# Two-layer hybrid decoder: y behind the output projection's sums, two norm blocks on ScalarE, layer 1's first steps inside the down projections

## The chip, the cores and the metric

The program runs on the 8 cores of one Trainium2 chip. Each core computes one of the 8 sequences of the batch by itself; the cores exchange nothing. The metric is the device time of the slowest core in microseconds (us), lower is better.

## The reference, cut to what matters

```python
D_MODEL, BATCH, SEQ, DEPTH, D_FF = 1024, 8, 2048, 2, 2816
for l in range(DEPTH):
    shift1, scale1, gate1, shift2, scale2, gate2 = split(silu(c) @ ada_w[l] + ada_b[l], 6)
    h = rms_norm(x, norm1_g) * (1 + scale1) + shift1
    u_pool, r_q, r_k, r_v, r_g, g_q, g_k, g_v, g_a, g_g = split(h @ w_in[l])
    # A: causal pooling, windows 2/4/8/16, per-group linear
    # B: chunkwise retention, 4 heads, rotary q/k, per-head rms norm, silu(r_g)
    # C: chunked gated linear attention, 4 heads, decay from (g_a @ gla_wa2 + gla_ba),
    #    per-head rms norm, silu(g_g)
    x = x + gate1 * (concat(A, B, C) @ w_out[l])
    h = rms_norm(x, norm2_g) * (1 + scale2) + shift2
    a, g = split(causal_depthwise_conv(h @ w_up[l], width=3))
    x = x + gate2 * ((silu(g) * a) @ w_down[l])
return rms_norm(x, final_g)
```

## The kernel before

x stays in SBUF as X, channels on partitions, in 8 blocks ("duos") of 256 tokens. Weights are loaded from DRAM as they are used; the float32 ones that become bfloat16 go through POOL's queue, plain copies through SyncE's (SP). All engines run programs written out by hand, in a fixed order, with semaphores between them: `p_` counts what PE has done, `v_` VectorE (DVE), `a_` ScalarE (ACT), `g_` GpSimd (POOL), `d_` a transfer. An engine that waits holds everything behind it in its program.

**Start.** 16 blocks of ada_w (the modulation of layer 0) are loaded and multiplied, then w_in. `pe_begin` (L694) runs chunk 0's projections row by row as w_in lands.

**Mixer**, per layer. A chunk is 128 tokens, 16 chunks; `pe_iter`, `dve_iter`, `act_iter` and `pool_iter` (L767, L1411, L1119, L546) are one step t of a software pipeline, t = -4 to 17. Step t finishes chunk t (scores `L780`, mask, state, outputs, head norm, product with the gates) and does the input projections of chunk c = t+1 (`pe_proj`, L745: eight matmuls for each group of up to 384 columns; q/k of the retention into bank 5, v into 2 and 3, u into 6, q/k of the gated attention into 4, the gates r_g and g_g last). From t = 2 on, half of the output projection of duo (t-2)//2 is done in each step, in two parts b = 0 and 1 (`pe_wo`, L754, PSUM banks 4 and 5). VectorE adds each part to X (`dve_wo`, L1403, two instructions, counter v_x). At the end of step t VectorE makes y (L1453, both operands in SBUF) from the normed outputs (y1, L1449), PE transposes y (L907), VectorE copies it to yT. `pool_gate` (L540 to L544) splits the gate logs for PE's running sums `pe_cs` (L761). In steps 0 to 10 of layer 0 PE also takes in three more ada_w blocks a step (`pe_mod`, L669; loaded by POOL, L482, into a ring of three). The norm of the duo two ahead runs beside this: squares on ACT, sums on POOL (`pool_sqs`), `1/rms` on ACT (`act_rstd`), product on POOL (L560 and L590, 2048 elements), scale and shift on VectorE (`dve_h`, L1408).

W_out's rows for group A and C are scaled by ScalarE (L1193) from staging buffers `wst` (two), into which SP loads them; the other rows come by POOL (L509). Scaling is done in steps -1, 0 and 1.

At the end of the mixer (t = 13 to 15) the second norm of duos 0 to 3 is made (`pe_n2` L740, `act_n2rs`, `pool_n2` L530). Its scale and shift is done by POOL for duos 0 and 1 (L535) and by VectorE for duos 2 and 3 (`dve_n2`, L1394, eight instructions each), in steps 15 and 16.

**FFN**, per layer, two halves (hf) of 1024 tokens; r = 2*layer + hf. For each of 22 blocks j: w_up (a ring of three, `pool_wu`), 32 matmuls (L957), convolution on ACT and DVE (L1254, L1507, L1508), silu, product on POOL (L621). Then eight `w_down` blocks m (`pool_wd`, a ring of three) with 44 matmuls each (L977). Two or three of them are asked for ahead of the j loop. In r = 1 POOL loads layer 1's w_in between the downs, and the first norms of layer 1 (steps -4, -3) are put between them; PE goes to step -2 after the last down and VectorE's last sum. The last FFN half (r = 3, `pe_down_last`, L1009) has five more w_down buffers, asked for after the last up projection; squares, sums and scales of the final norm run between its groups (`act_final`, `pe_final` L1047, `dve_final` L1535).

## Time and profile before

| | before |
|---|---|
| time, us | median 1583.3, lowest 1581.91 |
| the profiled execution, us | 1580.11 |
| its span, slowest core (4) | 1578.7 |
| spans of the eight cores | 1569.9 to 1578.7 |
| PE / DVE / ACT / POOL busy | 93% / 63% / 52% / 51% |
| mean granted clock, all cores | 0.991 to 0.995 |
| DMA | 148.6 MB, mean 94 GB/s |

The page gives busy times of each engine, the queries list waits, instructions in order of time, and loads with the time from issue to landing ("L754 <- DVE arena L1403" reads: the engine sat idle before its instruction of line 754 until VectorE's of line 1403 had finished). Times count from the start of the span. A granted clock of 1.00 is 2.4 GHz, 0.50 is 1.2 GHz.

### The profile page before, as it was taken

The numbers are of one execution on the slowest core, as the hardware profiler recorded it, in microseconds if no ns is written. First come the engines' busy times: TensorE is split into PE (matmuls) and PEld (weight loads), VectorE is DVE, ScalarE is ACT, GpSimd is POOL, SyncE is SP. The second block draws the span as 40 slices with busy tenths as digits, with TensorE's granted clock in tenths as the row PEclk, the third lists the DMA queues.
The fourth block names the chain that finished last, engine by engine and source line by source line (L and its number), as shares of the span: only waits on it lengthen the run. The fifth ranks groups of instructions, "written<-read, shape, count | busy, mean of one in ns | idle before, by whom it ended". The sixth has DMA issues, their size and how long they took to land.

```text
span 1578.7 us, 29815 instructions; the slowest of 8 cores (1569.9 to 1578.7 us)
## 1 busy us (share of the span) xinstructions
PE 1470.6 (93%) x10239; PEld 848.3 (54%) x10239; DVE 994.4 (63%) x1368; ACT 822.6 (52%) x1419; POOL 798.2 (51%) x714
## 2 busy tenths in 40 slices
PE   1479999999999999999997999999999999999998
PEld 0356777764444444444445777776444444444457
DVE  5556776777777327776135677777777632777545
ACT  3375566555666307777126566664554420666432
POOL 3455665575777525777454555556343450434301
PEclk9989999999999999999999999999999999999999
DMA  9973341028776537774871000002644442544262
GB/s 274 185 189 68 72 82 19 2 42 170 157 153 146 99 91 149 152 154 120 142 146 41 2 2 2 2 2 41 106 78 81 72 87 48 107 80 71 47 176 108
DMA packets 40273, 148.60 MB, mean 94 GB/s; under 512 B 5568, under 2 KB 5824, under 8 KB 38208
## 3 DMA queue, kind: packets, MB, share of 16 engines
q0 software_dynamic: 26304, 90.31, 33.7%
q1 hardware_dynamic: 13392, 54.03, 11.0%
q10 hardware_dynamic: 432, 2.36, 0.4%
q8 instruction: 87, 1.43, 0.4%
q14 instruction: 58, 0.48, 0.1%
HBM read 228.58 MB, written 8.39 MB: 150 GB/s over the span
## 4 chain that ended last, share of the span: by engine, by line
PE 80%; DMA 7%; DVE 6%; issue 3%; ACT 3%; POOL 1%; DVEq 0%; SPq 0%; ACTq 0%; POOLq 0%
PE ps L957 36%; PE ps L745 14%; PE ps L977 13%; PE ps L754 6%; PE ps L1036 3%; DMA arena<-ada_w 2%; DMA arena<-w_in 2%; DMA arena<-w_up 2%; DVE arena L1408 1%; PE ps L732 1%; PE ps L907 1%; PE ps L780 1%; PE ps L740 1%; DVE arena L1394 1%; DVE arena L1403 1%
## 5 line engine op out<-in xcount | busy, mean ns | idle before, releaser
L957 PE MATMUL ps<-arena 128*128 128x512 bf16 x2784 | 602.2, 379 | 1.7 <-DVE arena L1508 0.8
L957 PEld LDWEIGHTS ps<-arena 128*128 128x128 bf16 x2784 | 272.1, 98 | 330.7 <-issue 3.5
L621 POOL TENSOR_TENSOR arena<-arena 128x1024 bf16<-128x1024 f32 x88 | 207.2, 2354 | 263.2 <-ACT arena L1262 263.2
L1507 DVE SCALAR_TENSOR_TENSOR arena<-ps,arena 128x1023 f32<-128x1023 f32 x176 | 225.8, 1283 | 147.4 <-ACT arena L1254 147.2
L745 PE MATMUL ps<-arena 128*128 128x384 bf16 (+1 forms) x1736 | 294.7, 322 | 0.4 <-issue 0.2
L1508 DVE SCALAR_TENSOR_TENSOR arena<-ps,arena 128x1022 f32<-128x1022 f32 x176 | 225.6, 1282 | 18.4
L1254 ACT ACTIVATE arena<-ps,arena 128x1022 f32<-128x1022 f32 (+1 forms) x176 | 212.3, 1206 | 0.0
L745 PEld LDWEIGHTS ps<-arena 128*128 128x128 bf16 x1736 | 165.0, 99 | 87.7 <-issue 6.4
L977 PE MATMUL ps<-arena 128*128 128x512 bf16 x924 | 201.0, 379 | 0.6 <-DVE arena L1527 0.6
L1527 DVE SCALAR_TENSOR_TENSOR arena<-ps,arena 128x512 f32<-128x512 f32 (+2 forms) x80 | 50.7, 643 | 210.6 <-PE ps L977 150.2
L977 PEld LDWEIGHTS ps<-arena 128*128 128x128 bf16 x924 | 90.3, 98 | 107.9 <-issue 1.0
L754 PE MATMUL ps<-arena 128*128 128x256 bf16 x1024 | 124.2, 276 | 9.7 <-ACT arena L1193 6.4
L1253 ACT ACTIVATE arena<-ps,arena 128x1 f32<-128x1 f32 x176 | 52.3, 347 | 152.9 <-PE ps L957 152.9
L754 PEld LDWEIGHTS ps<-arena 128*128 128x128 bf16 x1024 | 100.4, 99 | 26.5 <-issue 10.6
L607 POOL TENSOR_TENSOR arena<-arena 128x1024 f32<-128x1024 f32 x48 | 113.1, 2358 | 2.6 <-DVE arena L1394 2.6
L1262 ACT ACTIVATE arena<-arena 128x1024 f32<-128x1024 f32 x88 | 93.0, 1057 | 11.4 <-DVE arena L1508 11.3
L530 POOL TENSOR_TENSOR arena<-arena 128x2048 f32<-128x2048 f32 x16 | 73.7, 4606 | 22.9 <-DVE arena L1394 15.0
L1250 ACT COPY arena<-ps 128x2 f32<-128x2 f32 x88 | 14.3, 162 | 133.8 <-PE ps L957 133.8
L1403 DVE SCALAR_TENSOR_TENSOR arena<-ps,arena 128x256 f32<-128x256 f32 x128 | 55.5, 477 | 34.5 <-PE ps L754 34.5
L499 POOL DMA_DIRECT2D arena<-w_down x32 | 18.0, 566 | 110.4 <-PE ps L977 90.8
L1036 PE MATMUL ps<-arena 128*128 128x128 bf16 (+2 forms) x660 | 69.1, 265 | 2.4 <-DMA arena<-w_down 2.4
L1258 ACT ACTIVATE arena<-arena 128x1024 f32<-128x1024 f32 x48 | 50.7, 1056 | 30.5 <-POOL arena L607 27.9
(191 smaller groups left out, 1901.6 us busy)
## 6 DMA issues: line engine op xcount, KB each, us to landing
arena<-w_up POOLq DMA_DIRECT2D x88, 512.0 KB, 6.1
arena<-ada_t SPq DMA_DIRECT2D x48, 512.0 KB, 4.9
arena<-w_down POOLq DMA_DIRECT2D x32, 704.0 KB, 9.4
arena<-w_in POOLq DMA_DIRECT2D x16, 644.0 KB, 17.8
arena<-ada_w SPq DMA_DIRECT2D x16, 512.0 KB, 15.0
arena<-ada_w POOLq DMA_DIRECT2D x32, 256.0 KB, 6.5
outT<-arena SPq DMA_DIRECT2D x7, 1024.0 KB, 4.0
arena<-xT SPq DMA_DIRECT2D x6, 1024.0 KB, 6.9
```

The source lines that it names most:

```text
L530: g_n2.up(e.tensor_tensor(dst, X[:, du], rstd.unsqueeze(1).broadcast_to([128, KC, 256]), ALU.mult))
L607: g_am.up(e.tensor_tensor(adar[i % 3], adar[i % 3], crow, ALU.mult))
L621: g_act.up(e.tensor_tensor(actb[:, j, :], Y[:, j % 2, 0, :], Y[:, j % 2, 1, :], ALU.mult))
L745: ins = e.matmul(ps[bank][:, 0:c1 - c0], hT[:, c // 2 % 2, k, 128 * (c % 2):128 * (c % 2) + 128], Win[:, k, c0:c1], start=(k == 0), stop=( ...
L754: ins = e.matmul(ps[4 + b][:, 256 * i:256 * i + 256], Wout[:, k, (m0 + i) * 128:(m0 + i + 1) * 128], yT[:, (t - 2) // 2 % 2, k, :], start= ...
L957: ins = e.matmul(pair(u)[:, 512 * tb:512 * tb + 512], wu[:, J % 3, k, 128 * q:128 * q + 128], src[:, k, :], start=(k == 0), stop=(k == KC ...
L977: ins = e.matmul(ps[6 + tb], w[:, j, :], actb[:, j, 512 * tb:512 * tb + 512], start=(j == 0), stop=(j == NJ - 1))
L1036: ins = e.matmul(b[:, 0:w_], w[:, j, :], actb[:, j, c0:c0 + w_], start=(j == 0), stop=(j == NJ - 1))
L1254: a_y.up(e.activation(Y[:, j % 2, q, 2 * hf:1024], pair(u)[:, 2 * hf:1024], AF.Identity, bias=col(("cb", l), ch, 1), scale=c2))
L1262: a_silu.up(e.activation(Y[:, J % 2, 1, :], Y[:, J % 2, 1, :], AF.Silu))
L1507: chain(e, e.scalar_tensor_tensor(Yb[:, 1:1024], P[:, 0:1023], col(("cw", l), 44 + ch, 1), Yb[:, 1:1024], ALU.mult, ALU.add))
L1508: v_conv.up(e.scalar_tensor_tensor(Yb[:, 2:1024], P[:, 0:1022], col(("cw", l), ch, 1), Yb[:, 2:1024], ALU.mult, ALU.add))
```

## The change

What it does, in the order of the program:

1. *Start*: POOL's loads of W_out rows 2 to 4 move from ahead of step -2 to behind step 0, for layer 0; the second part of the constants is smaller (Pprev: 64 columns for 512). `wst` gets a third buffer, and ScalarE scales three blocks in step -1 and two in step 0, none in step 1. ScalarE copies chunk 0's v ahead of the gate input. PE does chunk 1's v projections before the running sum and the transposes of chunk 0; in step 0 chunk 1's gated q/k projection moves from behind u to ahead of the state sums, and in step 1 chunk 2's q/k projection of the retention.
2. *Every step t >= 2*: VectorE's `dve_wo` of part 1 moves ahead of y.
3. *End of the mixer*: duos 2 and 3 of the second norm are scaled by ScalarE (`act_h2`), in step 15; VectorE's two go. SP's load of `crow` then waits for ScalarE's.
4. *FFN*: w_down loads 0 to 2 are asked for at j = 6, 9 and 12 and not ahead of j = 0. In r = 3 block 3 has a buffer outside the region of w_up and h2 and is asked for at j = 15.
5. *Between the layers*: the first norms of layer 1 are done one or two downs earlier (POOL's steps -4, -3 at m = 2, 3; PE's sums at m = 3, 6; VectorE's `dve_h` at m = 4, 6), the gate input inside m = 7, w_in's rows 2 and 3 both at m = 1 and row 7 at m = 5. Layer 1 starts like layer 0 (`pe_begin_again`, `pe_second`): all of chunk 0's projections back to back, then three of chunk 1's, before the scores of chunk 0.
6. *Final norm*: the squares of the first four blocks alternate between two buffers, each made ahead of the Ln of the one before.

The core of the diff:

```diff
@@ sp_program
-                e.wait_ge(a_wo.sem, nn(5 * l + i - 1))
-                d_wst[i % 2].up(... wst[i % 2] ...)
+                e.wait_ge(a_wo.sem, 5 * l + (i - 1 if i > 2 else 0))
+                d_wst[WSB[i]].up(... wst[WSB[i]] ...)      # WSB = (0, 1, 2, 1, 2)
@@ pool_mixer
+            for t in range(-2, 0):                         # l == 1
+                pool_iter(e, l, t)
+        if l == 1:
+            pool_wout(e, l)
...
-        for t in range(-2, 18):
+        for t in range(-2 if l == 0 else 0, 18):
             pool_iter(e, l, t)
+            if l == 0 and t == 0:
+                pool_wout(e, l)
@@ pool_ffn
-            for m in range(2 if hf == 0 else 3):
-                pool_wd(e, r, m)
             for j in range(NJ):
                 J = 22 * r + j
                 if J + 3 < 44 * (l + 1):
                     pool_wu(e, J + 3)
+                if j in (6, 9, 12)[:2 + hf]:
+                    pool_wd(e, r, j // 3 - 2)
+                if r == 3 and j == 15:
+                    pool_wd(e, r, 3)
...
-                    for k in ((0, 1), (2,), (3,), (4,), (5,), (6,), (7,))[m]:
+                    for k in ((0, 1), (2, 3), (4,), (5,), (6,), (7,), ())[m]:
                         pool_win(e, 1, k)
-                if r == 1 and m in (3, 4):
-                    pool_iter(e, 1, m - 7)
+                if r == 1 and m in (2, 3):
+                    pool_iter(e, 1, m - 6)
+                if r == 1 and m == 4:
+                    pool_sqs(e, 9)
+                if r == 1 and m == 5:
+                    pool_n1(e, 9)
@@ pe_mixer, new
+    def pe_begin_again(e):
+        e.wait_ge(d_small.sem, 288); e.wait_ge(a_ga.sem, 9); e.wait_ge(v_conv.sem, 88)
+        p_gl.up(e.matmul(ps[0][:, 0:192], gaT[:, 0:128], wa2b, start=True, stop=True))
+        pe_proj(e, 0, 256, 640, 5, p_qkr)
+        pe_proj(e, 0, 1792, 2176, 3)
+        pe_proj(e, 0, 1408, 1792, 4, p_qkg)
+        e.wait_ge(v_dn.sem, 32)
+        p_gl.up(e.matmul(ps[7][:, 0:192], gaT[:, 128:256], wa2b, start=True, stop=True))
+        pe_cs(e, 16, ps[1], 0)
+        pe_proj(e, 0, 640, 1024, 2, p_v)
+        pe_proj(e, 0, 0, 256, 6, p_u)
+        e.wait_ge(a_e1.sem, 17)
+        pe_proj(e, 0, 1024, 1408, 0, p_gr)
+        e.wait_ge(a_eb.sem, 17)
+        pe_proj(e, 0, 2192, 2576, 1, p_gg)
+
+    def pe_second(e, l):
+        e.wait_ge(v_rb.sem, 16 * l + 1)
+        pe_proj(e, 1, 256, 640, 5, p_qkr)
+        e.wait_ge(a_v.sem, 16 * l + 1)
+        pe_proj(e, 1, 640, 1024, 2)
+        pe_proj(e, 1, 1792, 2176, 3, p_v)
+        if l == 0:
+            e.wait_ge(d_cbt.sem, 16)
+            pe_cs(e, 0, ps[6], 256)
+        pe_tr(e, 16 * l)
+        e.wait_ge(v_tr.sem, 16 * l + 1)
+        pe_cs(e, 16 * l + 1, ps[6], 192)
@@ pe_iter
+        if t == 0:
+            pe_qkg(e, l, t)
+        if t == 1:
+            e.wait_ge(v_h.sem, 8 * l + 2); e.wait_ge(v_rb.sem, n); e.wait_ge(a_ga.sem, 8 * l + 2)
+            pe_proj(e, c, 256, 640, 5, p_qkr)
@@ pe_down
+                    if r == 1 and m == 6 and tb == 0:
+                        e.wait_ge(a_ln.sem, 9)
+                        pe_st(e, 9)
+                    if r == 1 and m == 7 and tb == 0:
+                        e.wait_ge(d_win.sem, 128); e.wait_ge(v_h.sem, 9)
+                        pe_ga(e, 0, ps[5])
@@ act_iter
+        if t == 15:
+            act_h2(e, l, 2)
+            act_h2(e, l, 3)
@@ act_h2, new
+        e.wait_ge(g_n2.sem, 8 * l + du + 1); e.wait_ge(p_gg.sem, 16 * (l + 1)); e.wait_ge(v_der.sem, 2 * l + 2)
+        for k in range(KC):
+            ins = e.activation(h2_of(du)[:, k, :], nxn[du][:, k, :], AF.Identity, bias=modT[...], scale=a12[...])
@@ dve_mixer
-            if t == 15:
-                dve_n2(e, l, 2)
-            if t == 16:
-                dve_n2(e, l, 3)
@@ dve_iter
+        if in_w(t):
+            dve_wo(e, l, t, 1)
         if in_t(t):
             e.wait_ge(v_y1.sem, g + 1); e.wait_ge(a_sgr.sem, g + 1); e.wait_ge(a_sgg.sem, g + 1); e.wait_ge(p_yt.sem, g)
             v_y.up(e.tensor_tensor(ybuf, sqO, sg[:, t % 2], ALU.mult))
-        if in_w(t):
-            dve_wo(e, l, t, 1)
@@ act_final
-        a_osq.up(e.activation(sq2[:, :, 0:w_], X[:, i, :, 0:w_], AF.Square))
+        if i == 0 or i > 3:
+            act_osq(e, i)
+        if i < 3:
+            act_osq(e, i + 1)
```

## Rows read from the trace of the kernel before

**Rows 1.** The page, busy us (share of the span) of each engine.
```profile
PE 1470.6 (93%) x10239; PEld 848.3 (54%) x10239; DVE 994.4 (63%) x1368; ACT 822.6 (52%) x1419; POOL 798.2 (51%) x714
```
**Rows 2.** Waits of PE over the span: us in total, times, longest us.
```profile
PE ps L726 <- DVE arena L1403: 4.0, 7, 0.8
PE ps L669 <- DMA arena<-ada_w: 3.7, 3, 1.8
PE ps L754 <- DVE arena L1403: 3.3, 2, 1.6
PE ps L1036 <- DMA arena<-w_down: 2.4, 1, 2.4
PE ps L1047 <- ACT arena L1268: 2.2, 2, 1.5
```
**Rows 3.** Timeline (start us, us, instruction), layer 0's first steps, 87 to 125 us.
```profile
87.18 0.60 PE L780 MATMUL ps<-arena 128*128 128x256 bf16 x4
...
91.43 1.66 POOL L482 DMA_DIRECT2D arena<-ada_w  x3
...
98.08 0.60 PE L780 MATMUL ps<-arena 128*128 128x256 bf16 x4
...
103.15 0.34 PE L669 MATMUL ps<-arena 128*128 128x1 bf16 x8 [0.94 <-DMA arena<-ada_w]
...
121.63 3.57 PE L754 MATMUL ps<-arena 128*128 128x256 bf16 x16 [3.19 <-ACT arena L1193]
```
**Rows 4.** Timeline, from the last down of r = 1 into layer 1.
```profile
817.73 0.75 DVE L1527 SCALAR_TENSOR_TENSOR arena<-ps,arena 128x512 f32<-128x512 f32 x1 [4.00 <-PE ps L977]
...
833.40 0.60 PE L780 MATMUL ps<-arena 128*128 128x256 bf16 x4
...
841.83 3.63 PE L745 MATMUL ps<-arena 128*128 128x384 bf16 x24
...
850.33 0.60 PE L780 MATMUL ps<-arena 128*128 128x256 bf16 x4
...
866.86 0.60 PE L780 MATMUL ps<-arena 128*128 128x256 bf16 x4
...
870.73 2.91 PE L754 MATMUL ps<-arena 128*128 128x256 bf16 x16 [3.19 <-ACT arena L1193]
...
951.90 1.91 PE L754 MATMUL ps<-arena 128*128 128x256 bf16 x16
```
**Rows 5.** The w_down load issued at 770.57 (its landing), and where PE begins m = 5.
```profile
DMA to landing us min/median/max: 15.7/15.7/15.7
...
788.85 0.27 PE L836 MATMUL ps<-arena 128*128 128x128 bf16 x2
```
**Rows 6.** Timeline, VectorE and POOL at 825 us.
```profile
824.75 4.51 POOL L560 TENSOR_TENSOR arena<-arena 128x2048 f32<-128x2048 f32 x1
...
825.37 4.10 DVE L1439 TENSOR_TENSOR arena<-arena 128x192 bf16<-128x192 f32 x1 [0.24 <-DVE arena L1437]
```
**Rows 7.** Timeline, step 15 of layer 0 (first two rows) and of layer 1.
```profile
344.29 0.96 DVE L1449 TENSOR_TENSOR arena<-ps,arena 128x768 f32<-128x768 f32 x1 [0.91 <-ACT arena L1147]
...
345.92 5.22 POOL L530 TENSOR_TENSOR arena<-arena 128x2048 f32<-128x2048 f32 x1
...
1088.92 0.96 DVE L1449 TENSOR_TENSOR arena<-ps,arena 128x768 f32<-128x768 f32 x1 [0.91 <-ACT arena L1147]
...
1089.59 0.42 ACT L1110 ACTIVATE arena<-arena 128x256 f32<-128x256 f32 x1
...
1090.19 0.96 DVE L1453 TENSOR_TENSOR arena<-arena 128x768 bf16<-128x768 f32 x1 [0.31 <-DVE arena L1449]
...
1090.28 5.24 POOL L530 TENSOR_TENSOR arena<-arena 128x2048 f32<-128x2048 f32 x1
...
1091.07 0.87 DVE L1403 SCALAR_TENSOR_TENSOR arena<-ps,arena 128x256 f32<-128x256 f32 x2
...
1091.40 0.50 PE L907 MATMUL ps<-arena 128*128 128x128 bf16 x6 [1.01 <-DVE arena L1453]
```

More of the change, by code:

```diff
@@ L53 @@
 _o = 0
[L54 removed]
+for _nm, _n in (("ident", 128), ("causal", 128), ("Pcur", 512), ("Pprev", 64), ("Pfirst", 512)):
     CBT[_nm] = (_o, _n); _o += _n
@@ L399, in build, with n_ws @@
     WSC = (0, 1, 5, 6, 7)
+    WSB = (0, 1, 2, 1, 2)
+    def n_ws(l, i):
+        return 16 * ((1, 2, 2)[WSB[i]] * l + (2 if i > 2 else 1))
     FBW = (256, 256, 256, 256, 256, 256, 256, 128)
@@ L503, in pool_mixer @@
             e.wait_ge(p_mod.sem, 16)
+            for i in range(3):
+                pool_mod(e, i)
         else:
             e.wait_ge(p_dn.sem, 32); e.wait_ge(v_dn.sem, 32)
-        for i in range(QN[l], min(QN[l] + 3, QN[l + 1])):
-            pool_mod(e, i)
-        for k in (2, 3, 4):
-            d_wout.up(e.dma_start(out=Wout[:, k, :], in_=w_out[l][k * 128:(k + 1) * 128, :]), 16)
-        if l == 0:
+            for t in range(-2, 0):
+                pool_iter(e, l, t)
+        if l == 1:
+            pool_wout(e, l)
+        else:
             d_cbt.up(e.dma_start(out=cbt[:, 256:NCB], in_=cbt_d[:, 256:NCB]), 16)
@@ L520, in pool_mixer, with pool_wout @@
                     pool_wu(e, 44 * l + j)
+    def pool_wout(e, l):
+        for k in (2, 3, 4):
+            d_wout.up(e.dma_start(out=Wout[:, k, :], in_=w_out[l][k * 128:(k + 1) * 128, :]), 16)
     def pool_n2(e, l, du):
@@ L634, in pool_ffn @@
             for m in range(8):
-                if m + 3 < 8:
+                if m + 3 < 8 and (r < 3 or m > 0):
                     if r < 3:
@@ L689, in pe_mixer @@
         else:
-            e.wait_ge(v_dn.sem, 32)
-        for t in range(0 if l == 0 else -2, 18):
+            pe_begin_again(e)
+        pe_second(e, l)
+        for t in range(18):
             pe_iter(e, l, t)
@@ L765, in pe_cs, with pe_qkg, pe_st @@
         p_cs.up(ins)
+    def pe_qkg(e, l, t):
+        g = 16 * l + t
+        e.wait_ge(v_h.sem, 8 * l + (t + 1) // 2 + 1); e.wait_ge(v_x.sem, n_x(l, t, 0))
+        e.wait_ge(v_qkg.sem, g + 1); e.wait_ge(a_pm.sem, nn(g))
+        pe_proj(e, t + 1, 1408, 1792, 4, p_qkg)
+    def pe_st(e, du):
+        e.wait_ge(g_sqs.sem, du + 1)
+        for b in range(2):
+            ins = e.matmul(S01[:, b, :], onesb, sqs[:, 128 * b:128 * b + 128], start=True, stop=True)
+        p_st.up(ins)
     def pe_iter(e, l, t):
@@ L833, in pe_iter @@
         if st_duo(t - 1) is not None:
-            e.wait_ge(g_sqs.sem, 8 * l + st_duo(t - 1) + 1)
-            for b in range(2):
-                ins = e.matmul(S01[:, b, :], onesb, sqs[:, 128 * b:128 * b + 128], start=True, stop=True)
-            p_st.up(ins)
+            pe_st(e, 8 * l + st_duo(t - 1))
         if in_c(t):
-            if t == -1:
-                e.wait_ge(d_win.sem, 128); e.wait_ge(d_cbt.sem, 16)
             e.wait_ge(v_h.sem, 8 * l + c // 2 + 1)
@@ L953, in pe_up @@
                 if j == 0 and q == 0:
-                    e.wait_ge(v_n2.sem, 6 * l + 4 * hf + 2 * tb)
+                    if hf == 0:
+                        e.wait_ge(a_h2.sem, 2 * (l + 1))
+                    else:
+                        e.wait_ge(v_n2.sem, 4 * l + 2 + 2 * tb)
                 src = h2t if hf == 0 and tb == 0 else h2[tb]
@@ L1046, in pe_final @@
         for k in range(KC):
-            ins = e.matmul(ps[3][:, 0:FBW[i]], onesb, sq2[:, k, 0:FBW[i]], start=(k == 0), stop=(k == KC - 1))
+            ins = e.matmul(ps[3][:, 0:FBW[i]], onesb, osq[i % 2 if i < 4 else 0][:, k, 0:FBW[i]], start=(k == 0), stop=(k == KC - 1))
         p_ost.up(ins)
@@ L1122, in act_iter @@
         n = 16 * l + c
-        if in_c(t) and n != 1:
-            act_gate(e, n, ps[6][:, 256:448] if n == 0 else ps[6][:, 0:192])
+        if in_c(t) and c != 1:
+            act_gate(e, n, ps[6][:, 0:192] if c > 0 else ps[6][:, 256:448] if l == 0 else ps[0][:, 0:192])
+        if l == 1 and c == 0:
+            e.wait_ge(p_dn.sem, 32); e.wait_ge(v_dn.sem, 32)
         if 13 <= t < 16:
@@ L1128, in act_iter @@
             act_n2sq(e, l, 3)
-        if st_duo(t - 1) is not None and n != 0:
+        if st_duo(t - 1) is not None and c != 0:
             act_rstd(e, 8 * l + st_duo(t - 1))
@@ L1462, in dve_iter @@
             v_tr.up(ins)
-        if t == -1:
+        if t == -1 and l == 0:
             dve_h(e, l, 1)
@@ L1494, in dve_ffn @@
                     dve_n2(e, l, 3 + m)
-                if r == 1 and m == 6:
+                if r == 1 and m == 3:
                     e.wait_ge(a_am.sem, 48)
```

153 lines of the change are left out of this document (74 added, 79 removed).

## The prediction

> **What bounds the kernel now.** First the page [rows 1]: PE is busy for 93% of the span, the others for two thirds at most. So an edit pays only where PE stands still or runs at the lower clock. Then the waits of PE [rows 2]: after the start, which waits for loads that this change doesn't touch, some 55 us of idle time are left in 1500, in four places: layer 0's first steps, the end of each mixer, the way from layer 0 to layer 1, and the last downs. The FFN halves and the middle steps of layer 0 have next to none. Last the timelines of these places [rows 3, 4, 6, 7], which show what PE waits for in each, and that after a wait of 3 us its next matmuls take half as long again or more.
>
> **1. Start.** Marks are the scores (L780) of steps 0, 1, 2.
> - Chunk 1's v projections move ahead of the transposes, where PE now waits. Scores 0, now at 87.18 [rows 3], can come earlier by at most these two projections, 2.5 us (24 matmuls take 3.63, [rows 4]); but POOL's gate for chunk 1 doesn't get faster, so I take 1.
> - Step 1 then waits for three ada_w blocks: asked for at 91.43, used up at 103.15 + 0.34, the wait is 3.7 [rows 2, 3]. W_out leaves POOL's queue, which is good for them. But SP no longer stands behind a fourth scaling before it asks for X's block 4: with three buffers it asks right after step -1's scalings, so 1 MB more runs beside these loads. Bounds for the gain when the three are used up: 0 (as late as now), and 5 (no wait: scores 1 at 98.08 - 1, half a microsecond of other work and 1 for the three, against 103.5). I take 1.5, near the low end; the first item's 1 is inside it, as a wait for a load takes it back.
> - Rest of step 1: q/k ahead of u ends a wait for VectorE of half a microsecond, and less runs at the low clock: 1.2 (0 to 2.2).
> - Step 2: the wait of 3.19 for the last scaling goes, since all five are done in step 0 [rows 3]. Sixteen matmuls that took 3.57 take 1.91 elsewhere [rows 3, 4]: 1.7 more, and 0.9 for the short matmuls behind them. 5.8 (3.2 to 5.8).
> Sum 8.5, bounds 3 to 13. A rule of the Trainium skill bears on the second item (DMA: Bandwidth & Descriptors, Queues, rings and completion order): each DMA engine takes its queues in turn, packet by packet, so X's block does slow the ada_w blocks. By it the item stays near its low end; without the sharing it would be near 5.
>
> **2. Sums ahead of y, steps 2 to 14.** The gate input (L726) waits 4.0 us in 7 steps for the sums of part 1 [rows 2]; that goes. y comes later by the pair of sums, 0.87, less the gap of 0.31 in front of y, which they now fill: 0.56 [rows 7]. In steps 2 to 12 the transposes (L907) come after the r_g projection, and in even steps after the gate input, and y is there by then: cost 0 (what hides it is the r_g projection, 1.2 us; without that, 0.56 a step). In steps 13 and 14 VectorE is late, and there 0.2 of slack leaves 0.35 each: four times, 1.4. With part of the 4.0 kept back by other waits: +2.4 (0 to 4).
>
> **3. Step 15 and the end of the mixer.** Here I see a new wait. In rows 7, layer 1: y1 ends at 1089.88. y starts at 1090.19 and POOL's product for duo 3 (L530, 2048 elements) at 1090.28, right after it. Moved behind the sums, y comes up at 1090.7, with POOL already in its instruction. Rows 6 show what then happens: a VectorE instruction with both operands in SBUF (L1439, as y), a quarter of y's size, that came up 0.6 after such a POOL instruction took 4.10, until 0.2 us past POOL's end. POOL's product takes 4.5 when nothing holds it, so y would end at 1090.28 + 4.5 + 0.9 = 1095.7. The transposes, now at 1091.40, come at 1095.7: 4.3 later. In layer 0, y1 ends at 345.25, y would come up at 346.0, POOL's product at 345.92: 0.1 us decides, and I take it as held too. Behind the transposes PE has the last eighth of the output projection and the first up projections, so nothing covers it.
> The Trainium skill (SBUF — State Buffer, Who interferes with whom) says that of two such instructions of VectorE and GpSimd the one that starts first keeps a port pair to its end, and the other is blocked. Rows 6 agree; by the rule the 4.3 is paid in full, and by the unmoved y of rows 7 alone nothing would be seen.
> The other side: VectorE's scaling of duos 2 and 3 goes to ScalarE, idle then. Its 16 instructions at 0.42 for 256 elements [rows 7] are under 7 us. They begin when PE has 8 matmuls of the up projection and the 64 of steps 16 and 17 (8 us at 1.91 for 16) still ahead of the matmul that needs them; so they cost 0, and by what they were later than 8 us if that cover were gone. PE's wait of 1.6 for the sums of step 16 goes, twice [rows 2]. In the FFN's first steps, w_down no longer stands in front of w_up and VectorE starts earlier: 1.0 in layer 0, 0.2 in layer 1. After the new idle time of over 4 us the low clock costs some 2 (rows 3 and 4: 1.7 + 0.9 and 1.0 + 0.6 after waits of 3.19).
> Layer 0: -4.3 - 2.0 + 1.6 + 1.0 = -3.7. Layer 1: -4.3 - 2.0 + 1.6 + 0.2 = -4.5. Together **-8.2**. Where y is not held, a layer gives 1.6 + 1.0 (or 0.2) - 0.5 (y later, as in 2) = +2.1 (or +1.3).
>
> **4. Between the layers.** Now the last down ends at 817.7, and scores 0, 1, 2 are at 833.40, 850.33, 866.86; step 2 then waits 3.19 for a scaling [rows 4]. In the new order PE has work right behind the downs: chunk 0's six full groups and u (6 x 1.2 + 0.9), three groups of chunk 1 (3.6), gate sums and transposes (1.5), and a wait for VectorE's copies of 1.3. That is 15: scores 0 at about 834 with three groups already done. Step 0 then has the work of layer 0's step 0, 98.08 - 87.18 = 10.9 [rows 3], so scores 1 are at 845 (5 earlier). Step 1 takes 15.6 to 16.5: scores 2 at 861 (5.6 earlier). Step 2 saves the 3.19 and the low clock behind it (2.91 against 1.91, and 0.6 more): 4.8. Sum 10.4 + 0.9 = 11.3.
> Against it: POOL's queue. One more w_in load comes ahead of the w_down block of m = 5. It lands at 770.6 + 15.7 = 786.3 now and one load of about 4 us later then, 790; PE is there at 788.9 [rows 5]: a wait of about 1. PE now asks for all of w_in half a block before the last down ends, where it asked behind it; its last load is asked for as late as now, so what it is late would be paid, and I put that at 0 with 2 in the bound. **+10.4**, bounds 7 (a wait for w_in, low clock) and 13.5.
>
> **5. Last downs.** Block 3's wait of 2.4 and the wait of 1.5 for the squares go [rows 2]: block 3 is loaded before the up projections end, and block 4 takes its place in the queue: it lands where block 3 did, one group (5 us) ahead of its use less the 2.4 saved. PE works on without other idle time there. +3.9 (2.4 to 3.9).
>
> **Sum.** 8.5 + 2.4 - 8.2 + 10.4 + 3.9 = 17.0 us less. The profiled execution took 1580.1, so 1563.1; the runs' median is 1583.3 and the lowest 1581.9, some 2.5 above it: **1565**.
>
> **Rivals.**
> - *y is held in one layer only* (layer 0's 0.1 us falls the other way): +5.8, 1560. For it: the narrow margin; against: rows 7 have POOL first.
> - *y is held in neither* (POOL's product comes later than I think, or the port is free): +5.8 more, 1554. For it: only that sums and y1 could come up earlier by 0.4; against: rows 6.
> - *The loads decide* (y held as forecast, the ada_w blocks no earlier, layer 1's w_in late): 4.5 less at the start, 3.4 less between the layers: 1573.
> - *Slower than before: the transposes wait for y in every step.* In odd steps PE's part 1 ends just as y1 does. If y then came 0.7 after PE is ready, in 26 steps, 18.2 are lost, and the 2.4 of part 2: 1565 + 20.6 = 1586. It turns the sign from 0.6 us a step on (17.6 less 2.4, over 26). Against it: the r_g projection between, 1.2 us.
> - *The change doesn't do what it says*: the waits removed come back at the next wait. Then parts 1 and 4 give half: it lies within the loads' case.
>
> **How the numbers follow.** Forecast 0.48, one layer 0.22, neither 0.15, loads 0.10, slower 0.05. The range for 8 in 10: from 1549 (neither held, and part of the upper bounds of 1 and 4) to 1576 (the loads' case and 3 for what else is missed). A measurement of this kernel can tell about 2%, 32 us, from no change: that is 1551. Under it lies only most of "neither" with parts 1 and 4 at their upper bounds, and a little of "one layer": 0.13. Over 1615 nothing that I can price: 0.02. Within 2%: 0.85.
>
> **What would show it.** y (L1453 before) of step 15 over 4 us long, in the timeline of both layers, and a PE wait of over 4 for it; no wait of the wo matmuls for ScalarE at step 2; scores 2 of layer 1 some 43 us behind VectorE's last sum of the downs (now 48.4, [rows 4]); no PE wait for w_down at the end; ada_w waits at step 1 still there. Wrong would be the forecast if step 15's y takes 1 us, or if PE waits for w_in within the last down of r = 1.

## The result, and the profile after

The changed kernel took 1571.9 and 1572.3 us where the kernel before took 1581.9 to 1583.8: a ratio of 0.9925, with a 95% interval of 0.9906 to 0.9945. Run again later, in five rounds on another occasion (run e9 below), it took 1573.9 to 1588.2 in ten executions, the median of which is 1579.8, where the kernel before stood at 1583.8: 0.9978 (0.9960 to 0.9997). Comparisons leave out executions in which one die ran at a lower clock. So the change is worth between 4 and 12 us, and the forecast of 1565 was too low by 7 on the first occasion and by 15 on the second.

The profiled execution (slowest core 2, 1570.7 us). The page's first part, to be read beside [rows 1], and PE's waits beside [rows 2] (us in total, times, longest):

```profile
PE 1466.4 (93%) x10239; PEld 845.5 (54%) x10239; DVE 975.8 (62%) x1336; ACT 838.5 (53%) x1451; POOL 797.4 (51%) x714
```

```profile
PE ps L772 <- ACT arena L1218: 10.3, 4, 3.5
PE ps L801 <- POOL arena L563: 6.1, 3, 3.9
...
PE ps L688 <- DMA arena<-ada_w: 5.3, 3, 3.5
PE ps L1010 <- DMA arena<-w_up: 4.6, 2, 2.6
PE ps L957 <- DVE arena L1528: 2.8, 6, 0.5
...
PE ps L1030 <- DMA arena<-w_down: 1.1, 1, 1.1
```

Every wait that the forecast removed is gone: the one for a scaling (3.19, [rows 3, 4]), the gate input's 4.0, the 3.3 for the sums of step 16, w_down's 2.4 and the squares' 1.5. Others have grown: those of the transposes (L772) for ScalarE's copy of u (10.3 us in four, 3.8 in two before), those for ada_w (5.3 for 3.7) and those for POOL's gate (L801, the longest 3.9 for 2.1). Two for w_up are new (4.6). VectorE has 32 instructions fewer and ScalarE 32 more, the scalings of duos 2 and 3; PE's busy time fell by 4.2 us at the same count of instructions.

The view of spans by core shows what the page of one core can't:

```profile
core 0: 1570.1 us, clock 0.993
core 1: 1565.4 us, clock 0.993
core 2: 1570.7 us, clock 0.994
core 3: 1566.9 us, clock 0.992
core 4: 1564.1 us, clock 0.992
core 5: 1554.6 us, clock 0.995
core 6: 1570.2 us, clock 0.991
core 7: 1558.4 us, clock 0.993
```

All eight do the same work. Before, they ended within 9 us of each other (1569.9 to 1578.7); now within 16. On the mean a core ends 9.8 us earlier (1565.0 for 1574.8), the slowest 8. So each core's timeline has to be read. The table has the lengths of the stages, the median of the eight cores (from PE's timelines: first matmul of the scores, of the up projections, of the downs), and the forecast's gain for each part; "changed again" is the profile of e9.

| stage | before | changed | changed again | forecast's gain, measured |
|---|---|---|---|---|
| start to scores 0 | 87.0 | 87.3 | 87.8 | |
| step 0, layer 0 | 10.9 | 15.1 | 15.1 | |
| step 1 | 19.0 | 21.6 | 21.2 | |
| step 2 | 21.5 | 16.4 | 16.4 | part 1: +8.5, **-1.9** |
| steps 3 to 14, layers 0; 1 | 196.5; 193.2 | 196.7; 192.6 | 196.7; 192.6 | part 2: +2.4, **+0.4** here |
| scores 15 to the first full up projection | 21.4; 21.5 | 19.9; 19.9 | 19.9; 23.1 | part 3: -8.2, **+3.1**, see below |
| up projections of r = 0; r = 1 | 149.7; 152.1 | 150.7; 152.2 | 149.5; 152.8 | (in part 3: +1) **-1.1** |
| downs m = 1 to 7 of r = 1 | 66.8 | 67.6 | 67.6 | |
| from there to scores 0 of layer 1 | 15.5 | 16.7 | 16.7 | |
| steps 0, 1, 2 of layer 1 | 16.9, 16.5, 20.9 | 13.2, 15.9, 15.8 | 13.6, 15.8, 15.8 | part 4: +10.4, **+7.4** |
| last up projection to the end | 94.0 | 90.8 | 90.8 | part 5: +3.9, **+3.2** |

**Step 15.** Two of the sixteen cases (eight cores, two layers) are far from the median: 25.9 us for 19.9 in core 0, layer 0, and 26.5 in core 6, layer 1. Timelines of VectorE and of POOL in layer 0, core 0 and then core 1:

```profile
343.41 0.96 DVE L1522 TENSOR_TENSOR arena<-ps,arena 128x768 f32<-128x768 f32 x1 [0.91 <-ACT arena L1215]
344.28 0.87 DVE L1476 SCALAR_TENSOR_TENSOR arena<-ps,arena 128x256 f32<-128x256 f32 x2
345.07 5.28 DVE L1528 TENSOR_TENSOR arena<-arena 128x768 bf16<-128x768 f32 x1
...
345.05 4.49 POOL L545 TENSOR_TENSOR arena<-arena 128x2048 f32<-128x2048 f32 x1
```

```profile
347.80 0.95 DVE L1528 TENSOR_TENSOR arena<-arena 128x768 bf16<-128x768 f32 x1
...
347.78 5.34 POOL L545 TENSOR_TENSOR arena<-arena 128x2048 f32<-128x2048 f32 x1
```

In both, the two starts lie 0.02 us apart. In core 0 POOL's product runs free (4.49) and y is held for 5.28, until 0.8 behind POOL's end; in core 1 y runs free (0.95) and the product takes 0.85 more. In all sixteen cases the two starts lie within 0.02 us: the forecast's mechanism, its price included, but decided by a tie. Below, a y that takes about 5 us is called held. PE's side of it in core 0:

```profile
350.60 0.80 PE L957 MATMUL ps<-arena 128*128 128x128 bf16 x6 [5.45 <-DVE arena L1528]
```

**The start**, core 2, timeline of PE: the running sum that waits for POOL's gate, the moved k group, the transposes, a full group, the ada_w blocks, transposes, scores 2; then POOL's request:

```profile
86.62 0.64 PE L801 MATMUL ps<-arena 128*128 128x192 bf16 x3 [3.90 <-POOL arena L563]
...
88.78 2.72 PE L785 MATMUL ps<-arena 128*128 128x384 bf16 x8
...
97.36 0.61 PE L772 MATMUL ps<-arena 128*128 128x128 bf16 x8 [3.45 <-ACT arena L1218]
97.80 1.46 PE L785 MATMUL ps<-arena 128*128 128x384 bf16 x8
...
105.47 0.34 PE L688 MATMUL ps<-arena 128*128 128x1 bf16 x8 [3.50 <-DMA arena<-ada_w]
106.66 0.35 PE L688 MATMUL ps<-arena 128*128 128x1 bf16 x8 [0.85 <-DMA arena<-ada_w]
108.00 0.35 PE L688 MATMUL ps<-arena 128*128 128x1 bf16 x8 [0.99 <-DMA arena<-ada_w]
...
120.76 0.61 PE L772 MATMUL ps<-arena 128*128 128x128 bf16 x8 [2.18 <-ACT arena L1218]
124.33 0.60 PE L832 MATMUL ps<-arena 128*128 128x256 bf16 x4
```

```profile
93.26 0.83 POOL L583 TENSOR_TENSOR arena<-arena 128x384 f32<-128x384 f32 x1 [5.94 <-DVE arena L1505]
...
94.79 1.66 POOL L489 DMA_DIRECT2D arena<-ada_w  x3
```

The ada_w blocks are asked for at 94.8, in the kernel before at 91.4 [rows 3], because POOL's R update ahead of them now waits for state matmuls that PE does behind the moved k group. Scores 2 come at 124.3. Over the eight cores their median went from 116.8 to 123.6: steps 0 and 1 take 6.8 us more, and the 5.1 that step 2 saves come behind that.

Waits are the smaller part of what step 0 lost. It grew by 4.2 us, its waits only by 1.3 (from 2.2 to 3.5, medians). In the kernel before, chunk 1's two v groups came behind the transposes, and scores 0 followed them at once. Now these groups run earlier, and PE stands 3.9 us for POOL's gate right in front of scores 0, in every core. Over step 0 the mean granted clock was 1.00 in all eight cores before; now it is 0.69 to 0.83, the median 0.77. The k group behind scores 0 takes 2.72 us where the same eight matmuls take 1.46 at 97.80. PE from 88 to 92 us, in the kernel before (core 4) and in the changed one (core 2); behind the busy time and the number of instructions stand the granted clock, the DMA share and GB/s:

```profile
88.00:92.00 4.00, 3.36 (x54) 1.00 0.85 214
...
88.00:92.00 4.00, 4.00 (x43) 0.50 0.50 132
```

No run took this wait away, so the price of the clock is an estimate from these figures: 4.2 less 1.3, about 2.9 us in step 0.

### The profile page after: what moved, and what is told of

Its sections match the earlier page's. It is cut to its first block, busy times and chain, and to the rows that moved or that the text cites. A ratio compares the mean times of both kernels' runs of the same rounds, so it can differ in the third digit from the quotient of the medians.

```text
span 1570.7 us, 29863 instructions; the slowest of 8 cores (1554.6 to 1570.7 us)
## 1 busy us (share of the span) xinstructions
PE 1466.4 (93%) x10239; PEld 845.5 (54%) x10239; DVE 975.8 (62%) x1336; ACT 838.5 (53%) x1451; POOL 797.4 (51%) x714
## 3 DMA queue, kind: packets, MB, share of 16 engines
q1 hardware_dynamic: 13392, 54.03, 10.3%
## 4 chain that ended last, share of the span: by engine, by line
PE 81%; DMA 5%; DVE 5%; ACT 3%; issue 3%; POOL 1%; SPq 0%; DVEq 0%; ACTq 0%; POOLq 0%
PE ps L1010 35%; PE ps L785 15%; PE ps L1030 12%; PE ps L794 6%; PE ps L1095 4%; DMA arena<-ada_w 2%; DMA arena<-w_up 2%; DMA arena<-w_down 1%; PE ps L957 1%; PE ps L772 1%; PE ps L832 1%; PE ps L780 1%; PE ps L874 1%; PE ps L723 1%; DVE arena L1408 1%
## 5 line engine op out<-in xcount | busy, mean ns | idle before, releaser
L1335 ACT ACTIVATE arena<-arena 128x1024 f32<-128x1024 f32 x88 | 93.0, 1056 | 11.9 <-DVE arena L1581 11.9
L555 POOL TENSOR_TENSOR arena<-arena 128x2048 f32<-128x2048 f32 x16 | 72.4, 4523 | 44.3 <-DVE arena L1528 27.2
L497 POOL DMA_DIRECT2D arena<-w_up x88 | 51.4, 585 | 83.8 <-PE ps L1010 81.0
L545 POOL TENSOR_TENSOR arena<-arena 128x2048 f32<-128x2048 f32 x16 | 74.0, 4627 | 23.0 <-DVE arena L1467 15.0
## 6 DMA issues: line engine op xcount, KB each, us to landing
arena<-ada_w SPq DMA_DIRECT2D x16, 512.0 KB, 14.5
```

Source lines behind the costliest of these rows:

```text
L545: g_n2.up(e.tensor_tensor(dst, X[:, du], rstd.unsqueeze(1).broadcast_to([128, KC, 256]), ALU.mult))
L1335: a_silu.up(e.activation(Y[:, J % 2, 1, :], Y[:, J % 2, 1, :], AF.Silu))
```

## Experiments

Ratios are to the kernel before on the same chip, with 95% intervals. Stage lengths are medians of eight cores unless it says otherwise.

**The tie, decided by a memset** (e2), which makes y a little later:

```diff
+        if t == 15:
+            e.memset(kcol[:, 6:7], 0.0)
         if in_t(t):
             e.wait_ge(v_y1.sem, g + 1); ...      # y
```

> The changed kernel with one VectorE memset of one column ahead of y in step 15, some 0.1 us. In the profile of the changed kernel y of step 15 and POOL's product for duo 3 start within 0.02 us of each other in all 16 cases; in two of them (core 0 in layer 0, core 6 in layer 1) y takes 5.28 us, in fourteen 0.95 while POOL's product takes 5.35 for 4.5. Theory: whichever comes first keeps the way to SBUF and the other is blocked to its end; 0.1 us later y is second everywhere. Then y takes some 5.2 in both layers of all cores, the stage from scores 15 to the first up projection takes 25.9 for 19.9 twice, 12 us for the cores that had none and 6 for cores 0 and 6: the slowest core goes from about 1571 to 1583, and the time to 1583 or so, no better than the kernel before. Rival: the two long ones are accidents of two cores, and a tenth of a microsecond costs a tenth: no change, 1572.

Measured: ratio 1.0004 (0.9975 to 1.0032), executions between 1584 and 1594, their median 1589 (1587 for the kernel before on that chip). y takes 5.27 to 5.29 in all sixteen cases, the stage 26.8 and 26.7 us. One VectorE instruction of 0.06 us costs two times 6.8: the theory, and the rival is out.

The start that the trace gives for y moved by less than 0.01 us in this run (from 1.66 behind y1's start to 1.67), so a recorded start isn't exactly the moment that decides. It is close to it. In the six profiles whose order at this place is that of the changed kernel (the changed kernel twice, e1, e4, e5, e7), y is held in 29 of 96 cases, and the nanoseconds of the trace sort them: POOL's start is 14 to 23 ns ahead of y's in the 29, and between 17 ns ahead and 16 ns behind in the other 67, with three cases on the wrong side of a line at 17 ns. So the way to SBUF seems to go to the one that is first each time, and which one that is differs from core to core by nanoseconds.

**And the other way** (e3), POOL's product behind y:

```diff
         if du < 3:
             e.wait_ge(g_h2.sem, 2 * l + du)
+        elif du == 3:
+            e.wait_ge(v_y.sem, 16 * (l + 1))
```

> The changed kernel with POOL's product for duo 3 waiting until y of step 15 is done (one microsecond later than now). Theory of the port: y is never second, POOL's product takes 4.5 instead of 5.35 and ends where it does now, ScalarE's scaling of duo 3 as well. The stage from scores 15 to the first up projection is 19.9 in both layers of all cores, with no case of 25.9. As the time is that of the slowest core and three cores stand at 1570 (two of them for a long y), the time falls by 1 to 4 us from 1572. Rival: the product is needed earlier, and a wait for it comes at the first up projections of duo 3: 1 us lost in both layers on every core, 1573 to 1574.

Measured: 0.9898 (0.9825 to 0.9971; only two executions stand behind it). No held y in sixteen; the stage is 19.8 to 20.1 on every core; the product starts 1.1 behind y and takes 4.53. The first up loops are not longer (149.5). Timelines, core 3:

```profile
345.50 0.95 DVE L1530 TENSOR_TENSOR arena<-arena 128x768 bf16<-128x768 f32 x1
...
346.59 4.54 POOL L547 TENSOR_TENSOR arena<-arena 128x2048 f32<-128x2048 f32 x1 [1.08 <-DVE arena L1530]
```

**The forecast's step alone.** e11 is the kernel before with the two lines of `dve_wo(e, l, t, 1)` moved ahead of y and nothing else.

> The kernel before with one part of the change alone: VectorE's second pair of sums of the output projection ahead of y, in all steps. There, POOL's product for duo 3 starts 1.63 us behind y1 in layer 0 and 1.36 in layer 1; y would now come up 1.66 behind y1 (0.87 for y1 and 0.79 for the sums, as in the changed kernel): 0.03 behind POOL's product in layer 0, 0.30 in layer 1. Theory (the forecast's step 3, with its own margin): y is held, 5.3 us, in all eight cores in layer 1, and in layer 0 in most, since it is 0.03 behind; the stage from scores 15 to the first up projection goes from 21.4 to 26 to 27 where it is. The sums in the middle steps give 1 to 2 back. In all 7 to 10 us slower than before: 1.004 to 1.006. Rival: y1 ends, and with it y starts, when POOL's product does, in a tie here too, so that only a third of the cases is held and the time is within 3 us of before.

Measured: 1.0062 (1.0046 to 1.0078), 9.9 us slower. y is held in all sixteen cases, 5.28 in layer 0 where it is 0.02 to 0.04 behind, and 5.00 in layer 1, 0.30 behind. Core 3, layer 1, beside [rows 7]:

```profile
1092.90 4.99 DVE L1455 TENSOR_TENSOR arena<-arena 128x768 bf16<-128x768 f32 x1
...
1092.58 4.49 POOL L530 TENSOR_TENSOR arena<-arena 128x2048 f32<-128x2048 f32 x1
```

The stage goes from 21.4 to 26.1 and from 21.5 to 27.2. This is the forecast's step 3, at its price, and the rival is out. What it had not seen is that the rest of the change moves the two starts against each other: from y1's start to POOL's product it is 1.63 and 1.36 in the kernel before, 1.64 in both layers of the changed one, because ScalarE's square of O no longer comes 0.26 late there in layer 1. y comes 1.66 behind y1's start: a tie.

**Sums behind y again** (e6), in the changed kernel (the reverse edit):

> The changed kernel with VectorE's second pair of sums of the output projection behind y again, in all steps. Theory: (1) from scores 3 to scores 15 the new order changed next to nothing, +0.2 us in layer 0 and -0.6 in layer 1 (medians of the eight cores against the kernel before), so these stages move by less than 0.7 each, to 196.5 and 193.2; the forecast on record had 2.4 in all. (2) In step 15 y comes up 0.8 us ahead of POOL's product for duo 3 and is never held: no case of 25.9 us from scores 15 to the first up projection, and a stage of 19.1 to 19.9. The time: equal or better by 1 to 3, since the slowest core no longer has a held y: 1569 to 1572. Rival: the moved sums are what the middle steps gained from, and the waits of 4.0 us for them come back in full: 2 to 4 us slower, 1575.

Measured: 0.9919 (0.9894 to 0.9945). No held y, though in layer 0 POOL's product starts only 0.01 to 0.03 behind it. (I had expected 0.8, and layer 1 has 0.4; why y comes up later in layer 0 is open.) Steps 2 to 14 together take 423.2 for 421.4, nearly all of the difference in layer 1: the moved sums are worth 1.8 us (forecast 2.4). The table against the kernel before shows only 0.4, as 1.4 of it falls into the two steps 2, which it books under parts 1 and 4. Step 15's stage is 19.7 with y first as with it second and free. So in the changed kernel the moved sums bring 1.8 on every core and lose 6 to 7 on those with a held y, and the slowest core is often one of these: without them the ratio is 0.9919, where the changed kernel has 0.9925 in its first measurement and 0.9978 in its second. The rival was near in the middle steps (1.8 for its 2 to 4 us) and wrong in the time.

**The loads in the FFN** (e4):

```diff
+            for m in range((2, 3, 2, 0)[r]):
+                pool_wd(e, r, m)
             for j in range(NJ):
-                if j in (6, 9, 12)[:2 + hf]:
+                if r == 3 and j in (6, 9, 12):
                     pool_wd(e, r, j // 3 - 2)
```

> The changed kernel with the first w_down blocks of the first three halves asked for ahead of the loop of up projections again, instead of after its steps 6, 9 and 12. Now PE waits 1.8 to 2.8 us for w_up in layer 0 on five of eight cores (at 427 to 446 in the first half, at 705 in the second), in layer 1 never; the kernel before had at most 1.1, at the start of the halves. Theory: in layer 0 the loop already shares its transfers with ada_w, 65% of the DMA time, and a w_down block of 704 KB in between puts off the w_up block behind it. Then these waits go, layer 0's first up loop takes 149.7 (median of the cores) for 150.7, no core has 152 or more, and the slowest core gains 1 to 4: 1568 to 1571. What should come back is a wait of up to 1 us for w_up at the start of a half, as before. Rival: the waits are accidents of the transfers of that execution, and the new kernel has as many: no change beyond 1 us.

Measured: 0.9933 (0.9905 to 0.9962), with three held y in its profile. (The waits named above are those of four cores, not five.) Layer 0's up loops: 149.3 to 150.3 in r = 0, and 152.1 in seven cores and 153.2 in one in r = 1. With the loads inside the loop (the changed kernel twice, e1, e2, e3, e5, e6, e7) 29 of 64 cores have a second loop (r = 1) over 153.0, up to 160.4; with the loads ahead (e4, e8, e10) 1 of 24. A wait for w_up there is up to 3.6 us, and waits for VectorE follow. With the loads ahead, waits of 0.3 to 0.9 came back early in the loops (at 348, at 371 to 378 and at 611), as expected. The size of the gain within one run can't be read from the ratio alone, since y's chance is larger.

**Groups behind the sums again** (e1) in steps 0 and 1:

```diff
-        if t == 0:
-            pe_qkg(e, l, t)
-        if t == 1:
-            ...
-            pe_proj(e, c, 256, 640, 5, p_qkr)
@@ and at their old places, behind the sums
-            if t > 1:
+            if t > 0:
                 pe_proj(e, c, 256, 640, 5, p_qkr)
-            if t > 1:
-                pe_qkg(e, l, t)
+            pe_qkg(e, l, t)
```

> The changed kernel with one thing undone: in steps 0 and 1 of both layers the k (gated) group, and in step 1 the q/k group, stand again behind the sums of O instead of ahead of them; the two v groups stay moved. Now the medians of the eight cores are 15.1 us for step 0 of layer 0 (before 10.9) and 21.6 for step 1 (before 19.0); 13.2 and 15.9 in layer 1. Theory: the groups moved ahead took away what lay behind the sums, so the transposes meet ScalarE's copy of u (3.45 us of waiting in step 0, 2.18 in step 1, 1.5 and 0.6 before), and they put off the ds matmuls, so that POOL's R update and the three ada_w requests queued behind it came 4.4 us later (95.8 for 91.4). Then step 0 falls to 12 to 13 us in both layers, the three ada_w requests come some 3 earlier, and layer 0's step 2 starts 3 to 5 us earlier; the whole gains 3 to 6 us: 1566 to 1569 where the changed kernel has 1572. Rival: the work is the same and the waits are set by VectorE and ScalarE alone, wherever the groups stand; then steps 0 and 1 together stay as they are, within 1 us.

Measured: 0.9949 (0.9921 to 0.9977), with five held y; the time did not gain what was expected. Step 0 fell as the theory has it, to 12.9 and 11.2 (for 15.1 and 13.2): PE has cover again, and in layer 0 its waits in this step are 1.0 us, less than the 2.2 of the kernel before. That the step still takes 2.0 more than there goes with its granted clock, 0.71 for 1.00. But layer 0's step 1 rose from 21.6 to 24.1. POOL asks for ada_w 1 to 2 us earlier and PE is done with it no sooner (at 108.8 for 107.6): from the request to the third block 14 to 17 us, 10 to 14 in the changed kernel, 10 to 12 before. Layer 1, without such loads, keeps 1.4 of its 2. So half of my theory fell: the late request does not set the start, something in the transfers does.

**X's block 4 later** (e7):

```diff
                 for i in range(4, 8):
                     e.wait_ge(v_h.sem, i - 2)
+                    if i == 4:
+                        e.wait_ge(a_wo.sem, 5)
                     sp_x(e, i)
```

> The changed kernel with X's block 4 asked for only behind the last scaling of layer 0, as in the kernel before (at about 101 us instead of 91). In the changed kernel PE is done with the three ada_w blocks of step 1 at 106.5 to 110.2, in the kernel before at 101.2 to 103.4; POOL asks for them 3 us later (at 92.1 to 96.8 for 90.1 to 92.5), and from the request to the third's use it takes 12 to 13 us for 10.8 to 11.7. Theory: the megabyte of X beside them takes the rest, so without it they are used up 2 to 4 us earlier, and scores 2 of layer 0 come at 120 instead of 123.5 (median of the cores, now between 117 and 125): 1568 to 1570. Rival: the request alone is late and the block of X costs nothing: scores 2 as now, 1572.

Measured: 0.9929 (0.9903 to 0.9956), with five held y. Step 1 takes 18.0 for 21.6 (20.6 to 23.3 in the other runs that keep the order of the changed kernel there), scores 2 come at 120.9 for 123.6: the theory, and the rival is out. POOL's request is as late as ever, but the waits for ada_w are 0.9 at most, and three cores have none. PE in core 4, whose ada_w matmuls of step 1 are one run of 24:

```profile
98.51 0.61 PE L774 MATMUL ps<-arena 128*128 128x128 bf16 x8 [3.45 <-ACT arena L1220]
...
104.52 0.74 PE L690 MATMUL ps<-arena 128*128 128x1 bf16 x24
```

A megabyte that SP asked for 11 us sooner than in the kernel before, because a third buffer let it, cost 3.6 us. (In e7 it is asked for at 104 to 108, later than I had expected.) The time did not follow (its profile's slowest core, 1571.3, has w_up waits in r = 1: 159.4).

**ScalarE's copy of u first** (e5) in steps 0 and 1 (`a_u`'s copy ahead of the two norm instructions that wait for VectorE):

> The changed kernel with ScalarE's copy of u in steps 0 and 1 moved ahead of its two small instructions for the norm of O (which wait for VectorE's reduction). Now PE's transposes wait 3.45 us for this copy in step 0 and 2.18 in step 1. Theory: the copy was only the last of two; right behind it stands VectorE's product for the gated k group, which ends at 97.37 where the copy ends at 98.0 (core 4, step 0), so the wait changes its name and shrinks by 0.6 to 0.8 a step. In layer 1 that is worth some 1.5 over steps 0 and 1 (29.1 to 27.6, medians of the cores); in layer 0 the gain of step 0 comes back in step 1 as a longer wait for the ada_w blocks, 0 to 1. Together 1.5 to 2.5, 1570 where the changed kernel has 1572. Rival: the copy alone held PE up, then steps 0 and 1 lose 3 us each and layer 1's two steps take 25 to 26: 5 us in all.

Measured: 0.9956 (0.9934 to 0.9978), with eight held y, the most of the runs with this order, and long w_up waits. The wait changed its name, to VectorE's product of the k group, and shrank: in core 4 from 3.46 to 2.60 in step 0 and from 2.18 to 1.25 in step 1. But the transposes of y (L957) now wait as well, 0.54 and 0.87:

```profile
95.56 0.61 PE L772 MATMUL ps<-arena 128*128 128x128 bf16 x8 [2.60 <-DVE arena L1524]
98.34 0.49 PE L957 MATMUL ps<-arena 128*128 128x128 bf16 x6 [0.54 <-DVE arena L1533]
...
115.94 0.61 PE L772 MATMUL ps<-arena 128*128 128x128 bf16 x8 [1.25 <-DVE arena L1524]
```

Step 0 went from 15.1 to 13.5 and 13.2 to 11.4; layer 0's step 1 took 1.0 of it back, waiting for ada_w, and layer 1's stayed. That is 1.8 in layer 1 (theory 1.5) and 0.5 in layer 0, and the rival is out. The number came near by luck: the theory had 0.6 to 0.8 less waiting in each step, but in step 0 all waits together fell by 0.3 us. The rest came with the granted clock, from 0.77 to 0.84 in layer 0 and from 0.87 to 1.00 in layer 1; why it rose isn't known.

**The changed kernel again** (e9), **and the tail alone** (e10, e3's and e4's edits together):

> The changed kernel itself, once more, for the time of the slowest core beside the kernel before on the same chip in five rounds. Theory: its time is drawn in each execution from two coin tosses a core (y of step 15 held or not, 6.9 us each) and from waits for w_up in layer 0 of 0 to 8 us; with 23 held cases in 80, in 8 cores nearly every execution has at least one core with one, and some have a core with two. So the first two runs, at 1572, were lucky or common: expected 1572 to 1580, a ratio of 0.992 to 0.996, and a spread between executions of 5 to 8 us, where the kernel before has 2 to 4. Rival: no chance in it, 1572 within 1 us again and two held cases of sixteen.

> The changed kernel with only the two edits against the unequal cores: POOL's product for duo 3 behind y of step 15, and the first w_down blocks of three halves ahead of the loop. Nothing is done for the start. Theory: most of what the changed kernel fails to deliver is in the slowest core: its mean core ends 8 us earlier than that of the kernel before (1568.8 for 1576.8), its slowest only some 4 us (1580 for 1584). Without held y and without the waits for w_up of layer 0 the cores are within 8 us of each other and the slowest ends at 1566 to 1569: a ratio of 0.989 to 0.991, and no case of 25 us or more from scores 15 to the first up projection. Rival: the unequal cores come from the start (scores 2 of layer 0 lie between 117 and 126), then the slowest stays at 1573 or more, 0.993 and up.

Measured: the changed kernel 0.9978 (0.9960 to 0.9997), 1573.9 to 1588.2, with six held y in sixteen, and core 0 with one in both layers is the slowest (1577.6). The chance is there and the rival out, but it costs more than I expected: the ratio and the spread of 14 us both lie outside what stands above. Tail alone: 0.9898 (0.9879 to 0.9917), 1566.5 to 1569.3, a spread of 3 us for 14. Two edits, neither of them at the start, are worth 0.8% of the time, 12 us of the slowest core. They also help the mean core, by 6.5 us against the kernel before on each chip (8.1 earlier without them, 14.6 with them), and the slowest more, as the holds and the waits for w_up fall on some cores and not on others. The cores still end 8 to 13.5 us apart, not within 8.

**All four together** (e8: the edits of e3, e4, e5 and e7):

> Four edits of the runs before, together in the changed kernel: POOL's product for duo 3 behind y of step 15, the first w_down blocks of three halves ahead of the loop, ScalarE's copy of u first in steps 0 and 1, X's block 4 asked for behind the last scaling. Theory: each gives what its stage gave alone, since they lie in different places. Medians of the cores: scores 2 of layer 0 at 120 or earlier (changed kernel 123.5), scores 2 of layer 1 some 1.8 earlier again, the stage from scores 15 to the first up projection 19.9 in all sixteen cases (in the changed kernel and its variants with that order, 23 of 80 cases had 25.6 or more), up loops of layer 0 at 149.5 and 152.1 with none over 154. Worth 5 to 6 us in every core and the tail on top of it: the slowest core is 1562 to 1566 where the changed kernel has 1572, a ratio of 0.985 to 0.989 to the kernel before. Rival: what the start gains comes back in later waits for transfers, which then meet the w_down blocks asked for ahead of the loop: only the tail is gained, 0.990 or more.

Measured: 0.9862 (0.9847 to 0.9876), 1561.5 to 1562.5: 21.7 us faster than the kernel before (medians), and the best version here; the rival is out. Three of its cores:

```profile
core 0: 1561.3 us, clock 0.995
core 1: 1556.5 us, clock 0.995
core 2: 1555.0 us, clock 0.997
```

All are between 1555.0 and 1561.3. Scores 2 of layer 0 come at 119.5, no y is held, the up loops of layer 0 are 149.8 and 152.1. The copy of u gave less here in layer 1 than alone (step 0 is 12.6, not 11.4); why wasn't looked into.

## Why the prediction was right or wrong

The time first measured, 1571.9, lies in the range of 1549 to 1576, and the change is within 2% on both occasions, as forecast. But the median of ten later executions is 1579.8, outside the range, and the total came near the forecast by luck, by errors of opposite sign: part 3 was 11.3 us better than booked, part 1 was 10.4 worse. By its own sign the forecast was wrong: it named a y of step 15 that takes 1 us, and in fourteen of sixteen cases y took 0.95. A typical core is nearest to the rival "y is held in neither", which had a chance of 0.15 and a time of 1554; the start is nearest to "the loads decide".

- **Part 1, the start: wrong, and outside its bounds.** Forecast +8.5 (3 to 13), measured -1.9. Step 2 was right (+5.1 for 5.8). The step that failed is what steps 0 and 1 would take, in three of its terms. The v groups moved ahead of the transposes were booked as a gain of 1, with POOL's gate as the bound on scores 0; that the wait for the gate would then stand right in front of scores 0, at 3.9 us, and that step 0 would go at a granted clock of 0.77 for 1.00, was in no term. This is about 2.9 of the 4.2 us that step 0 lost. The k and q/k groups moved ahead of the sums were what PE had to do while ScalarE and VectorE work on O; I costed the move as a wait removed and did not ask what stood behind the sums in their place. The transposes then waited 3.45 and 2.18 where they had waited 1.5 and 0.6. The item on step 1 took the ada_w request as unmoved; it came 3 later, behind POOL's R update. And the low bound of that item, "as late as now", was no bound: e7 shows X's block 4 alone to cost 3.6. The Trainium skill's rule (DMA: Bandwidth & Descriptors, Queues, rings and completion order) that each DMA engine serves its queues in turn, which stood beside this item, speaks for the block slowing the others; e7 agrees, with 3.6 us.
- **Part 2: right.** +2.4 (0 to 4); e6 gives 1.8.
- **Part 3: the mechanism right, its place wrong.** That y behind POOL's product is held to its end, and PE with it, is what e11 shows in sixteen of sixteen cases, at 5.0 to 5.3 us (forecast some 5), the stage 4.7 and 5.7 longer. In the changed kernel the margins of layer 1 (0.4 us) and layer 0 (0.1) both became a tie, POOL's start between 0.02 ahead and 0.02 behind, and y is held in three of ten. The step that failed is the 0.1 and the 0.4: I took y's new start from the new order and POOL's from the old trace, where the rest of the change moves it. The Trainium skill's rule (SBUF — State Buffer, Who interferes with whom) that a VectorE instruction with two SBUF inputs contends with a GpSimd one that reads SBUF, and that the order of issue decides who blocks, agrees with e2, e3, e6 and e11. With starts 0.02 apart the two decimals of a timeline don't tell which was first. A typical core, without the hold, gains 1.5 us a layer (forecast for that case 2.1 and 1.3, with 1.0 and 0.2 for w_up in them). The scaling on ScalarE takes 8.0 for 16 instructions (forecast under 7) and costs nothing, as forecast. The 1.0 for w_up in layer 0 was wrong in sign: the w_down loads came back inside the loop as waits.
- **Part 4: within its bounds, near the low one.** +10.4 (7 to 13.5), measured +7.4. The step that failed is again step 0, taken over from layer 0 as 10.9. It is 13.2: its wait for the copy of u is 3.45, and its granted clock 0.87 in the median; the one core at 1.00 takes 11.6. Scores 1 were to come at 845 and scores 2 at 861; in core 4, which starts layer 1's scores 0 at 834.0 as forecast, they come at 848.3 and 864.2. The way to scores 0 was summed too low as well: its terms give 14.5 us, and it is 16.7. The 0.9 at the end of the part's sum has no source. The w_down wait of about 1 is there (1.1 in core 2), and the 4.8 of step 2 is 5.2.
- **Part 5: right**, +3.2 for 3.9.
- **What the sum left out: the cores.** It was made for one core, as if all were equal. Each execution's time is the latest of eight cores, and the change adds two sources of difference, a tie and loads that collide. On the second occasion the mean core ended 8 us earlier than before (1568.8 for 1576.8), the slowest about 3.5.

Still open: why the first occasion's two executions were both below all ten of the second. Chance is enough if they had few holds (the profiled one had two), but a chip's own share in it wasn't tested. What remains of the wait at scores 0 (3.9 us for POOL's gate), and with it the lower clock of step 0, was not tried.

## What to carry to other kernels

Work moved ahead of a dependent chain leaves a hole behind: list what still covers the chain, at the new place, before a removed wait is booked as gain. Look at the granted clock behind a wait that moves, too: in step 0 here the waits grew by 1.3 us and the matmuls by 2.9. Where two engines share a way to memory and their long instructions start within some tenths of a microsecond of each other, treat it as undecided and put a wait between them in the order that is cheap; here one such wait, with loads taken out of a busy loop, was worth 12 us of the slowest core, and the two edits at the start another 5. On several cores, read the spans of all of them: a change can speed up the typical core and leave the slowest where it was. A load that may start earlier competes with the one needed first; give it a reason to wait.

## What the runs showed of the hardware

When VectorE and POOL come up for SBUF almost together, nanoseconds decide, and the same code goes either way: with recorded starts within 0.02 us y was held in 29 of 96 cases. A VectorE instruction of 0.06 us put in front of y made it 16 of 16. With POOL's start 0.02 to 0.04 ahead in the kernel before with its sums moved (e11, layer 0) it was 8 of 8, and with POOL's start 0.01 to 0.03 behind y (e6, layer 0) 0 of 8. The cost is lopsided: 4.3 us for y if it loses, 0.85 for POOL's product if that loses.
